# Moving the bias of gate and value from TensorE to VectorE in a hybrid encoder block

### What does this kernel compute?

```python
def reference(x, mem, ...):            # x (8, 4096, 1024), mem (8, 256, 1024)
    h = rms_norm(x, g_mix)
    u = h @ w_in + b_in                # 1792 columns: value 512 | gate 512 | q 512 | k 128 | v 128
    u_glu, q, k, v = jnp.split(u, split_pts, axis=-1)
    y_conv = conformer_conv_group(u_glu, ...)   # value * sigmoid(gate), depthwise conv (31), LayerNorm, swish
    y_attn = windowed_gqa_with_sink(apply_rope(q), apply_rope(k), v, sink)
    x = x + (concatenate([y_conv, y_attn]) @ w_out + b_out)
    x = x + memory_cross_attention(rms_norm(x, g_mem_q), rms_norm(mem, g_mem_kv), ...)
    x = x + swiglu(rms_norm(x, g_ffn), w_gate, w_up, w_down)
    return rms_norm(x, g_final)
```

### Which lines change?

Gate and value are projected without a bias matmul, the gate first. VectorE adds the bias of the gate out of bank 7 into `tht`, then that of the value out of bank 6 into `vbt`, two halves of the buffer that later holds the final gain; tanh runs in place on `tht`, and the gating reads `vbt`. The two biases are broadcast to all partitions by a DMA of their own. The load of the identity counts on the semaphore of the first projection weights, the biases on that of the last ones, and the transposes no longer count the loads of mask and output bias. The final gain is loaded after the last gating.

```diff
--- before.py
+++ after.py
@@ -170,7 +170,9 @@
     krot = [view(E0 + 15 + 0.25 * k, BF16, P) for k in range(2)]
     tht = [view(E0 + 15.5 + 2 * k, F32, 512) for k in range(2)]
     qks = [view(E0 + 19.5 + 1.875 * k, BF16, QKV) for k in range(2)]
-    bpad = view(E0 + 23.25, BF16, 1792)
+    bpad = view(E0 + 23.25, BF16, 768)
+    b_glu = view(E0 + 24.75, BF16, 1024)
+    vbt = [gfin[:, 512 * k:512 * k + 512] for k in range(2)]
     memT = view(195.625, BF16, KC, MEM)
 
 
@@ -207,8 +209,8 @@
 
 
 
-    d_wdw, d_mask, d_vec, d_bin, d_bdw = (
-        sem(n) for n in ("d_wdw", "d_mask", "d_vec", "d_bin", "d_bdw"))
+    d_wdw, d_mask, d_vec, d_bdw = (
+        sem(n) for n in ("d_wdw", "d_mask", "d_vec", "d_bdw"))
     d_win = [sem("d_win%d" % k) for k in range(KC // 2)]
     d_x = [sem("d_x%d" % k) for k in range(NX)]
     d_rope = [sem("d_rope%d" % k) for k in range(2)]
@@ -232,6 +234,7 @@
     tz, tz_dve, tz_act = sem("tz"), sem("tz_dve"), sem("tz_act")
 
     a_sq, a_var, a_pow, a_xn, a_tr, a_hT = sem("a_sq"), sem("a_var"), sem("a_pow"), sem("a_xn"), sem("a_tr"), sem("a_hT")
+    a_gb = sem("a_gb")
     a_pj, a_rp, a_rot, a_qk, a_qkc, a_th, a_glu = (
         sem("a_pj"), sem("a_rp"), sem("a_rot"), sem("a_qk"), sem("a_qkc"), sem("a_th"), sem("a_glu"))
 
@@ -275,6 +278,11 @@
     def hT_there(n):
 
         return (m_hT, n + 1) if n < NMP else (d_mx, 16 * (n - NMP + 1))
+
+    def win_there(k):
+
+
+        return d_win[k // 2], (48, 32, 32, 64)[k // 2]
 
     def tr_of(n):
 
@@ -423,32 +431,35 @@
         def a_trans(n):
             wpe.wait_ge(a_xn, n + 1)
             wpe.wait_ge(a_hT, n - 1)
-            wpe.wait_ge(d_mask, 48)
+            wpe.wait_ge(d_win[0], 48)
             pst = b16(bank[n % 2], KC)
             for k in range(KC):
                 i = pe.transpose(pst[:, k, :], xnb[n % 3][:, k * P:(k + 1) * P], ident[:])
             i.then_inc(a_tr, 1)
 
         def a_proj(n, bk, c0, w):
-            pe.matmul(bk[:, 0:w], ones_pad[:], bpad[:, c0:c0 + w], start=True, stop=False)
+            if c0 < 768:
+                pe.matmul(bk[:, 0:w], ones_pad[:], bpad[:, c0:c0 + w], start=True, stop=False)
             for k in range(KC):
-                wpe.wait_ge(d_win[k // 2], 32)
-                i = pe.matmul(bk[:, 0:w], hT[n % 2][:, k, :], w_in[k][:, c0:c0 + w], start=False, stop=(k == KC - 1))
+                wpe.wait_ge(*win_there(k))
+                i = pe.matmul(bk[:, 0:w], hT[n % 2][:, k, :], w_in[k][:, c0:c0 + w], start=(c0 >= 768 and k == 0), stop=(k == KC - 1))
             i.then_inc(a_pj, 1)
 
         def a_qkv(n):
             wpe.wait_ge(a_hT, n + 1)
             wpe.wait_ge(c_pad, 2)
-            wpe.wait_ge(d_bin, 16)
+            wpe.wait_ge(*win_there(7))
             wpe.wait_ge(a_rp, n - 1)
             a_proj(n, bank[2 + n % 2], 0, 512)
             wpe.wait_ge(a_rp, n)
             a_proj(n, bank[4], 512, 256)
 
         def a_gate(n):
-            wpe.wait_ge(a_glu, n)
+            wpe.wait_ge(a_hT, n + 1)
+            wpe.wait_ge(a_gb, 2 * n - 1)
+            a_proj(n, bank[7], 1280, 512)
+            wpe.wait_ge(a_gb, 2 * n)
             a_proj(n, bank[6], 768, 512)
-            a_proj(n, bank[7], 1280, 512)
 
         def a_qk_trans(n):
             wpe.wait_ge(a_rot, n + 1)
@@ -490,7 +501,7 @@
             for s_, _ in kb:
                 m = [b for b in (n - 1, n, n + 1) if b % 3 == s_][0]
                 wpe.wait_ge(d_qkv[s_], 16 * (m // 3 + 1))
-            wpe.wait_ge(d_mask, 48)
+            wpe.wait_ge(d_mask, 32)
             alone = n >= NLP
             for h2 in range(2):
                 bk = mix.take(s_exp, 8 * n + 2 * pp + h2 + 1)
@@ -544,7 +555,7 @@
             g, t = divmod(n, 4)
             wpe.wait_ge(l_y, 4 * g + 4)
             wpe.wait_ge(s_o, n + 1)
-            wpe.wait_ge(d_wo, 16)
+            wpe.wait_ge(d_wo, 32)
             bk = mix.take(o_add, 2 * n + u + 1)
             at["o", n, u] = bk
             c = slice(u * 512, (u + 1) * 512)
@@ -815,9 +826,8 @@
             act.copy(st[64:P, 640:768], pst[64:P, 512:640]).then_inc(a_qkc, 1)
 
         def a_tanh(n):
-            wact.wait_ge(a_pj, 4 * n + (4 if n < NB - 1 else 2))
-            wact.wait_ge(a_glu, n - 1)
-            act.activation(tht[n % 2], bank[7][:], AF.Tanh, scale=0.5).then_inc(a_th, 1)
+            wact.wait_ge(a_gb, 2 * n + 1)
+            act.activation(tht[n % 2], tht[n % 2], AF.Tanh, scale=0.5).then_inc(a_th, 1)
 
         def exps(n, pp):
             a = asm[n % 2]
@@ -1051,7 +1061,17 @@
         def a_gated(n):
             wdve.wait_ge(a_th, n + 1)
             wdve.wait_ge(d_vst[n % 3], 16 * (n // 3))
-            dve.scalar_tensor_tensor(v2t[n % 3], tht[n % 2], 1.0, bank[6][:], ALU.add, ALU.mult).then_inc(a_glu, 1)
+            wdve.wait_ge(a_gb, 2 * n + 2)
+            dve.scalar_tensor_tensor(v2t[n % 3], tht[n % 2], 1.0, vbt[n % 2], ALU.add, ALU.mult).then_inc(a_glu, 1)
+
+        def a_biased(n):
+            wdve.wait_ge(*win_there(7))
+            late = 0 if n < NB - 1 else 2
+            wdve.wait_ge(a_pj, 4 * n + 3 - late)
+            wdve.wait_ge(a_glu, n - 1)
+            dve.tensor_tensor(tht[n % 2], bank[7][:], b_glu[:, 512:1024], ALU.add).then_inc(a_gb, 1)
+            wdve.wait_ge(a_pj, 4 * n + 4 - late)
+            dve.tensor_tensor(vbt[n % 2], bank[6][:], b_glu[:, 0:512], ALU.add).then_inc(a_gb, 1)
 
         def a_rope(n):
             g, t = divmod(n, 4)
@@ -1154,7 +1174,7 @@
 
         def biased(n):
             xa = xr[n % NXR]
-            wdve.wait_ge(d_mask, 48)
+            wdve.wait_ge(d_mask, 32)
             wdve.wait_ge(d_xr[n % NXR], 16 * (n // NXR + 1))
             dve.tensor_tensor(xa, xa, bout[:], ALU.add).then_inc(x_b, 1)
 
@@ -1270,7 +1290,7 @@
                 residual(4 * w + t, u, bank[t], f_add)
 
         def z_scaled(n):
-            wdve.wait_ge(d_zero, 48)
+            wdve.wait_ge(d_wo, 32)
             wdve.wait_ge(z_pow, n + 1)
             xa = xr[n % NXR]
             dve.scalar_tensor_tensor(xa, xa, st_z[n % 2][:, 2:3], gfin[:], ALU.mult, ALU.mult).then_inc(z_x, 1)
@@ -1298,8 +1318,11 @@
             if n + 3 < NB + 2:
                 variance(st_a[(n + 3) % 4], a_sq, n + 3, a_var)
             if n == NB - 1:
+                a_biased(n)
                 a_gated(n)
             a_rope(n)
+            if n < NB - 1:
+                a_biased(n)
         a_evict(NB + 1)
 
         for s_ in range(44):
@@ -1425,7 +1448,7 @@
                 wpool.wait_ge(*kept(i - 4))
             pool.dma_start(out=ring[i % 4][:, 0:n], in_=src).then_inc(d_rc[i % 4], 16)
 
-        pool.dma_start(out=ident[:], in_=ident_d).then_inc(d_mask, 16)
+        pool.dma_start(out=ident[:], in_=ident_d).then_inc(d_win[0], 16)
         for k in range(KC):
             pool.dma_start(out=w_in[k], in_=w_in_d[:, k, :]).then_inc(d_win[k // 2], 16)
         pool.dma_start(out=mask[:], in_=mask_d).then_inc(d_mask, 16)
@@ -1435,7 +1458,8 @@
         for k in range(2):
             pool.memset(qks[k], 0.0).then_inc(c_zer, 1)
         wpool.wait_ge(c_zer, 1)
-        pool.dma_start(out=bpad[0:1, :], in_=b_in_d.unsqueeze(0)).then_inc(d_bin, 16)
+        pool.dma_start(out=bpad[0:1, :], in_=b_in_d[0:768].unsqueeze(0)).then_inc(d_win[3], 16)
+        pool.dma_start(out=b_glu, in_=b_in_d[768:1792].partition_broadcast(P)).then_inc(d_win[3], 16)
         pool.dma_start(out=bout[:], in_=b_out_d.partition_broadcast(P)).then_inc(d_mask, 16)
         wpool.wait_ge(c_pad, 2)
         for n in range(NB + 2):
@@ -1592,7 +1616,6 @@
         wsp.wait_ge(c_zer, 2)
         sp.dma_start(out=s_v[0:15, :], in_=zero[0:15, :]).then_inc(d_zero, 16)
         sp.dma_start(out=s_v[15 + S:NPAD, :], in_=zero[0:35, :]).then_inc(d_zero, 16)
-        sp.dma_start(out=gfin[:], in_=g_fin_d.partition_broadcast(P)).then_inc(d_zero, 16)
         for n in range(NX, NX + 3):
             x_load(n)
         for n in range(NB):
@@ -1605,7 +1628,7 @@
                 x_load(n + 8)
             if n == 14:
                 wsp.wait_ge(tz, NTZ)
-                wsp.wait_ge(d_zero, 48)
+                wsp.wait_ge(d_zero, 32)
                 vw_load(0, 0, 13, 10)
             if n == 30:
                 wsp.wait_ge(a_xn, NB + 2)
@@ -1620,6 +1643,8 @@
         sp.dma_start(out=bdw, in_=b_dw_d.partition_broadcast(P)).then_inc(d_bdw, 16)
         qkv_load(2)
         qkv_store(NB - 1)
+        wsp.wait_ge(a_glu, NB)
+        sp.dma_start(out=gfin[:], in_=g_fin_d.partition_broadcast(P)).then_inc(d_wo, 16)
 
         for s_ in range(44):
             if s_ in (11, 22, 33):
```

### What did one profiled run look like?

The page is one execution under the profiler, slowest core; times in us unless marked ns, Lnnn a source line. Parts: engine busy times, 40 slices in busy tenths (PEclk is TensorE's granted clock), DMA queues, the critical chain, the costliest instruction groups (busy, mean ns, idle before and its releaser), DMA issues.

```text
span 1893.7 us, 29882 instructions; the slowest of 8 cores (1876.5 to 1893.7 us)
## 1 busy us (share of the span) xinstructions
PE 1747.9 (92%) x9384; PEld 869.9 (46%) x9384; DVE 1179.3 (62%) x2623; ACT 728.3 (38%) x1588; POOL 115.5 (6%) x210
## 2 busy tenths in 40 slices
PE   5999997756789999999999999999999999999998
PEld 3555555643344554444444444444444444444443
DVE  6566665547656656775777577667755785764442
ACT  6444442234544443243434333442333343432211
POOL 2000000001000000000000000000000000000000
PEclk9999997578899999999999999999999999999999
DMA  9668763777108987746754585558457655755642
GB/s 202 123 165 207 165 148 125 255 228 179 61 6 205 187 188 215 233 117 161 220 163 135 165 228 140 152 144 252 139 133 183 201 142 142 222 141 143 211 151 106
DMA packets 226136, 316.44 MB, mean 167 GB/s; under 512 B 154982, under 2 KB 189336, under 8 KB 206647
## 3 DMA queue, kind: packets, MB, share of 16 engines
q1 hardware_dynamic: 220527, 281.45, 50.1%
q0 software_dynamic: 4736, 31.86, 11.0%
q10 hardware_dynamic: 720, 1.23, 0.2%
HBM read 254.77 MB, written 65.10 MB: 169 GB/s over the span
## 4 chain that ended last, share of the span: by engine, by line
PE 67%; DMA 14%; DVE 9%; issue 4%; SPq 3%; ACT 2%; POOL 1%; DVEq 0%; ACTq 0%; POOLq 0%
PE pair L712 13%; PE pair L696 11%; PE pair L685 11%; PE pair L436 10%; PE pair L574 5%; PE pair L591 4%; DMA arena<-arena 4%; DMA arena<-x 2%; DVE small L1113 2%; PE pair L552 2%; DMA bout<-b_out 2%; PE pair L554 2%; DMA out<-arena 2%; DMA arena<-s_y 2%; PE pair L530 2%
## 5 line engine op out<-in xcount | busy, mean ns | idle before, releaser
L696 PE MATMUL pair<-arena 128*128 128x512 bf16 x1408 | 336.8, 382 | 0.0
L685 PE MATMUL pair<-arena 128*128 128x512 bf16 x1408 | 333.0, 379 | 0.0
L712 PE MATMUL pair<-arena 128*128 128x512 bf16 x1408 | 320.0, 380 | 8.5 <-DVE arena L1265 8.4
L831 ACT ACTIVATE arena<-pair,small 128x384 bf16<-128x384 f32 (+1 forms) x256 | 144.5, 569 | 190.9 <-DVE small L1117 190.7
L436 PE MATMUL pair<-arena 128*128 128x512 bf16 (+1 forms) x1024 | 216.9, 357 | 0.0
L712 PEld LDWEIGHTS pair<-arena 128*128 128x128 bf16 x1408 | 137.4, 98 | 170.9 <-issue 13.3
L1163 DVE TENSOR_TENSOR arena<-pair,arena 128x512 f32<-128x512 f32 x192 | 128.0, 688 | 139.0 <-PE pair L554 69.7
L685 PEld LDWEIGHTS pair<-arena 128*128 128x128 bf16 x1408 | 136.9, 98 | 162.4 <-issue 3.8
L696 PEld LDWEIGHTS pair<-arena 128*128 128x128 bf16 x1408 | 137.9, 99 | 159.7 <-issue 5.4
L947 ACT ACTIVATE arena<-pair 128x512 f32<-128x512 f32 x176 | 104.9, 596 | 245.5 <-PE pair L685 231.9
L1388 POOL TENSOR_TENSOR small<-small 128x1 f32<-128x1 f32 x162 | 90.0, 557 | 1710.3 <-DVE small L1035 866.5
(11 more groups left out here) (119 smaller groups left out, 1930.6 us busy)
## 6 DMA issues: line engine op xcount, KB each, us to landing
arena<-s_gu SPq DMA_DIRECT2D x77, 1024.0 KB, 5.5
arena<-x SPq DMA_DIRECT2D x64, 512.0 KB, 7.9
arena<-s_wd SPq DMA_DIRECT2D x28, 1024.0 KB, 4.9
out<-arena SPq DMA_DIRECT2D x32, 512.0 KB, 7.2
arena<-w_gate_up POOLq DMA_DIRECT2D x11, 1024.0 KB, 11.7
s_gu<-arena SPq DMA_DIRECT2D x11, 1024.0 KB, 9.6
arena<-s_wd SPq DMA_DIRECT2D x14, 768.0 KB, 4.6
s_y<-arena SPq DMA_DIRECT2D x4, 2058.0 KB
```

The costliest lines, as they stand in the source:

```text
L685: i = pe.matmul(bank[2 * (c % 2)][:], w4[:, 0, k, (c % 2) * P:(c % 2 + 1) * P], hTf[:, k, :], start=(k == 0), stop=(k == KC - 1))
L696: i = pe.matmul(bank[2 * (c % 2) + 1][:], w4[:, 1, k, (c % 2) * P:(c % 2 + 1) * P], hTf[:, k, :], start=(k == 0), stop=(k == KC - 1))
L712: i = pe.matmul(bank[t][:], actT[:, c, t * P:(t + 1) * P], w3[:, c - c0, :], start=(c == 0), stop=(c == NFC - 1))
L831: act.activation(Pt[:, hh, 0:w1], at["sc", n, pp, h2][:, 0:w1], AF.Exp, bias=a[:, 1, hh:hh + 1], scale=0.125, accum_out=a[:, 2, hh:hh + 1] ...
```

### How long did it take before?

| | before |
|---|---|
| time, median of 3 runs | 1889.87 us (1883.59 to 2081.36) |
| the profiled execution: time, span of its slowest core | 1894.8 us, 1893.7 us |
| spans of the 8 cores | 1876.5 to 1893.7 us |
| PE, DVE, ACT, POOL busy | 92%, 62%, 38%, 6% |
| chain that ended last: PE, DMA, DVE | 67%, 14%, 9% |

### What did the forecast say?

The prediction took TensorE to set the first stage's pace, at 7.6 us a block. Savings of 14 (matmuls), 5 (gating wait) and 4 us (start) sum to 23: 1889.9 - 23 = 1867 us, range 1853 to 1882.

### What happened to the run time?

Run time went down by 0.62%.

| | before | after |
|---|---|---|
| time, median | 1889.87 us | 1878.58 us (1873.88 to 2117.36, 9 runs) |
| ratio, 95% interval | | 0.9938 [0.9925, 0.9951] |
| the profiled execution: time, span of its slowest core | 1894.8, 1893.7 us | 1880.68, 1879.6 us (core 6) |
| spans of the 8 cores | 1876.5 to 1893.7, mean 1883.8 | 1853.1 to 1879.6, mean 1866.1 |
| first projection matmul, mean of the cores | 51.0 us | 47.0 us |

In some executions, of either kernel, the cores of one die ran at a lower granted clock and took several per cent longer; medians are of all executions, ratios and means over executions leave these out.

A forecast was written before the change was run, and what follows sets the result against it.

The forecast's parts named there:

- Two bias matmuls less a block, 14 us: First stage, TensorE: two of four bias matmuls a block go, 0.22 us each, 64 of them, 14 us saved.
- Of TensorE's 8.7 us of waiting for the gating, 5 us go, because each bank comes free with its own addition: Projections: TensorE's wait for VectorE's gating shrinks by 5 us, as each bank comes free with its bias addition, before tanh.
- way to slower: First stage: VectorE's store waits in series with the additions, 8.4 us a block, 1915 us; slower by over 2% given 0.03.
- The start, 4 us: Kernel start: transposes need only the identity and run beneath the projection's wait for a broadcast; 4 us saved, an estimate.
- Two additions a block fit under TensorE: First stage: two additions of about 0.69 us bring VectorE to 6.0 us a block, under TensorE's new 7.1.
- The later stages move forward whole: Behind the first stage: later stages move forward whole, so the 23 us sum comes off the 1889.9 us.

### Why was the prediction right about the direction and the range, and its gain twice too large?

The main cause of the measured outcome: the kernel gained 11 us (ratio 0.9938 [0.9925, 0.9951]), the larger part because its first stage begins earlier. With the start alone, the identity counted on the first weights and everything else as before, the kernel took 1882.51 us, a ratio of 0.9965 [0.9953, 0.9977], 6.6 us of the 11. The matmuls taken away add about 5 us on top of that, where 14 were counted for them and 5 for a wait. With the bias moved and the transposes waiting for the output bias as of old, the ratio was 0.9995 [0.9984, 1.0005], with a first projection 1.8 us later than before. The matmuls taken away do shorten every undisturbed block, but in some blocks the store of q, k and v lands late, and TensorE's idle time, which should have fallen by 5 us, rose.

- Direction and range: 1867 us was forecast, 1853 to 1882 as the range, and within 2% held to be likeliest; 1878.6 us lies inside, at half of the forecast gain (11 of 23 us). That it lies inside is in part luck: the start gave more than was counted for it, and that covers some of what the other two terms lack.
- "Two bias matmuls less a block, 14 us": right for the pace. An undisturbed block takes 7.10 us, as forecast, and the core that was disturbed least finished its projections in 228.0 us, 17.8 us less than the best core of before. On the mean of the cores the projections became 11.7 us shorter, on the core that ended last 7.9 (255.5 to 247.6).
- "Of TensorE's 8.7 us of waiting for the gating, 5 us go, because each bank comes free with its own addition": this is the step that failed. The 8.7 us were those of the slowest core; the mean of the cores waited 4.6. Of that, 2.1 us before the last block's gate and value, the same on every core, did go. For the rest the cause of the wait was not the banks: in the kernel before with a third buffer for q, k and v, and its banks freed as ever, nothing but those 2.1 us is left. VectorE stood still for a store of q, k and v, 43.9 us in all on the core shown of before and 43.2 on that of after, and where it stood long, whatever VectorE does next is what TensorE waits for: the gating before, the rotary embedding of the keys after. TensorE's idle time rose from 4.9 to 6.2 us on the mean of the cores, and on the slowest from 9.0 to 11.1. After the longest pauses it ran at the lower clock too: of the 19.6 us between the core that was disturbed least and the one disturbed most, 10.0 are idle time. Three spells at a granted clock of 0.50 on the second (47.0 to 52.2, 120.4 to 123.9 and 192.1 to 199.0 us; none on the first) cost at most 7.7 more, 2.6 of it at the start and not behind a store. The prediction had the row with these 43.9 us, and used it only for its way to slower.
- The test of it: with three buffers for q, k and v in place of two, the projections took 229.5 us on the mean in place of 237.6, TensorE's idle time was 0.9 us, the cores lay within 6.6 us of each other there in place of 19.6, and the kernel took 1873.45 us, a ratio of 0.9909 [0.9888, 0.9929]. The kernel before with a third buffer has projections of 244.6 us in place of 249.3, and a ratio of 0.9972 [0.9942, 1.0001]. So the late stores are shown to hold the projections up, in the changed kernel more than before. In the time the third buffer gives both kernels about the same, 0.3%, with an interval of 0 to 0.6% on the one before; that late stores are also why the time gained only 11 us is therefore not shown.
- "The start, 4 us": right as to the first projection, 51.0 to 47.0 us on the mean of the cores. Alone it gave 6.6 us in the time, 2 us more than it moved the first projection. Up to 2 us of that fit TensorE's clock: behind its wait for the bias it had run at a granted clock of 0.50 up to 52.4 to 57.6 us, and with the earlier start the projections lose 1.4 to 1.7 us to such spells in place of 3.3.
- "Two additions a block fit under TensorE": right. The forecast was 6.0 us of VectorE a block; with three buffers an undisturbed core shows VectorE busy for 178.3 of 214 us, 5.9 us a block of 7.10, and TensorE for all of it. The changed kernel without the additions, and so without that bias, took 1878.81 us, a ratio of 0.9940, no less than with them. The way to slower that the prediction named, additions in series with the wait for the stores, did not come.
- "The later stages move forward whole": right. From the last projection to the end the means of the cores differ by 2.1 us.
- Missing altogether was that a mean gain and a gain of the slowest core are two things. Over the executions that count, the slowest core lies 9.8 us above the mean of the cores in the changed kernel, and 6.7 and 8.2 in the kernel before on two other chips.

Why the stores turn into longer waits in the changed kernel is argued, not shown. The casts that share the DMA engines with the stores are issued every third block, so they come closer together; the longest stores do take longer, up to 17.2 us in place of 12.4. Without the additions TensorE waited no less (8.6 us), which speaks against VectorE's load as the reason. Open is also why the parts do not add up: the start alone and the move alone give 6.6 and 1 us, both together 11 to 12. In the kernel with the move alone the first projection begins at 52.8 us, 1.8 later than before, which accounts for a part.

### What carries over to other kernels?

When work is taken from the engine that sets the pace, look for waits that are hidden below the old pace and have a length of their own, such as landings of stores: they can set the next limit. Here one buffer more was worth 8 us of a stage from which 14 us of matmuls had been taken, though less in the time of the kernel. Do not count a wait as gone because the semaphore it stands on changes; ask what the engine that is waited for was itself waiting for, and whether the core that the number comes from is like the others. And where the slowest of several cores is timed, read the idle time and the span of the stage on every core, not on one: a change of pace that shifts the mean can leave the slowest core nearly where it was.

### What did the runs show of the hardware that was not expected?

A store of 240 KB that lands in 4.1 to 5.2 us in the median of a core took up to 17.2 us in the changed kernel, and up to 19.6 in the one with three buffers. In the case that was followed, a cast of 1 MB on the other queue was issued 0.2 us before it. The cast's 32 packets of 32 KB took 3.6 to 4.9 us each, and twice, for 2.7 and 2.6 us, no other packet began while 16 of them were under way; they took 48.4% of the DMA engines' time from 174 to 192 us for a quarter of the bytes. All 31 stores over 10 us, of 252 on the eight cores, shared the engines with a cast. And a pause of TensorE costs more than its length: after 5.9 us of standing still, sixteen matmuls took 5.20 us in place of 3.45, with a granted clock of 0.59 over the 6 us from 194 to 200.
